# Dealing w_in's rows to partitions in sixteens, with the norm weights loaded element by element

## The chip, the cores and the metric

The kernel runs on the eight cores of one Trainium2 chip. Every core runs the same program on its own order of the tokens, with no exchange between cores. The metric is the device time in microseconds of the slowest core.

## The reference

One layer over 256 tokens of width 2048. What matters here is the head of it: the input is normalised, scaled per feature by `norm_g` and multiplied by one wide weight matrix that feeds every branch.

```python
D_MODEL = 2048; SEQ = 256; DEPTH = 1
...
h = rmsnorm(x, norm_g)                       # y = x * rsqrt(mean(x*x) + eps) * g
proj = h @ w_in                              # w_in: (2048, 13392) float32
(c_q, c_kv, k_rope, z_a, u_b, z_b, q_c, k_c, v_c, gate_lr, z_c, gates) = jnp.split(proj, ...)
...                                          # attention, pooling and gated linear attention branches
merged = jnp.sum(g * p, axis=2)
return x + merged @ w_out                    # then a final rmsnorm
```

The sum over the 2048 features of `h @ w_in` may be taken in any order, as long as the features of `h` that stand on a partition meet the same rows of `w_in` there.

## The kernel before

Each core owns 32 tokens and holds all 256, with its own last. It streams all weights, 162 MB in float32, through a ring of 22528 columns (float32) per partition. SyncE (SP in the profile) issues the two DMAs of x and then every weight DMA, in the order of the list `STREAM`; one DMA fills one slot of the ring. Before it issues slot s it waits on `slot_used` until TensorE is done with what lay there (`ROOM_AFTER[s]`). Of the first kind of slot, "a" (5184 columns of w_in for one k-tile of 128 features, 16 such slots), four fit into the ring, so SP issues four of them at once and the fifth only when TensorE has used the first. "g" slots (7184 columns) and "vc" slots (2 x 1024 columns) hold the other columns of w_in.

x lies in `x_tok` with the tokens on partitions, in two blocks of 128. ScalarE (ACT) sums its squares (lines 675 and 677), GpSimd makes the inverse root (939, 941), VectorE puts it on a diagonal (`rstd_diag`, 767). TensorE then multiplies 128 columns of x_tok as the stationary operand by that diagonal (379), which gives x transposed, features on partitions, one k-tile after the other. ScalarE (684) and VectorE (776) take the k-tiles out of PSUM in turns, scaled by `g_norm`, into `hT`; both wait on `gains_landed` first. TensorE goes on to the pooled x (388), zeroes some banks (404), and then runs stage "a" (411 to 423) over the 16 "a" slots. Ahead of stage "a" it also waits for `rows_landed`. A third use of x_tok as stationary operand comes late (607).

The small inputs are loaded by DMAs that ScalarE issues at the very start of its own instruction list, ahead of its first computation: constants, the gains (`gain`, 28 columns: 16 of norm_g, 12 others), rows, spread, positions, gate weights, mask (lines 665 to 671).

Of the kernel before, what the change touches and what calls it, by code (L numbers as in the profile page):

```python
# [29 lines left out]
P = 128  # L30
# [16 lines left out]
KT = D // P  # L47
# [126 lines left out]

def trunk_kernel(nc, x, positions, consts, mask, rows, spread, gains, gate_w, small_w, w_in, mla_w_uq, mla_w_ukT, mla_w_uv,
                 pool_w, w_branch, w_out, out):
    w_in_d = w_in.rearrange("(t p) n -> p t n", p=P)
    source = {
        "a": w_in_d[:, :, 0:A_COLS], "g": w_in_d[:, :, C_LR:C_LR + G_COLS],
        "vc": w_in_d[:, :, C_VC:C_VC + WIDTH],  # L180
# [8 lines left out]
    with ExitStack() as ctx:  # L189
        def sb(name, shape, dt=F32):  # L190
            return ctx.enter_context(nc.sbuf_tensor(name, shape, dt))[tuple(slice(None) for _ in shape)]

        def sem(name):
            return ctx.enter_context(nc.semaphore(name))


        ring = sb("ring", [P, RING])
        x_tok = sb("x_tok", [P, TB, D])
        h_all = sb("h_all", [P, KT * SEQ])
        hT = h_all.rearrange("p (k t) -> p k t", k=KT)  # L200
        h_own = sb("h_own", [P, KT, OWN])
# [27 lines left out]
        gain = sb("gain", [P, KT + 2 * LT + G_HEADS])  # L229
# [17 lines left out]
        coefT = sb("coefT", [P, TB, P])  # L247
# [3 lines left out]
        band_norm, causal_norm = sb("band_norm", [P, P]), sb("causal_norm", [P, TB, OWN])  # L251
# [17 lines left out]
        bank = [ctx.enter_context(nc.psum_tensor(f"bank{k}", [P, NCOL], F32))[:, :] for k in range(8)]  # L269
# [5 lines left out]
        gains_landed, pos_landed, gate_w_landed = (sem("gains_landed"), sem("pos_landed"), sem("gate_w_landed"))  # L275
# [32 lines left out]
        def group(j):  # L308
            return slice(j * OWN, (j + 1) * OWN)
# [6 lines left out]
        GLA_BANKS = (1, 2, 0, 3)  # L316
# [25 lines left out]
        def _(pe):  # L342
            mm = nc.tensor.matmul
# [30 lines left out]
            for a in range(KT // 2):  # L374
                if a >= 3:
                    pe.wait_ge((hT_even, hT_odd)[(a - 3) % 2], 2 * ((a - 3) // 2 + 1))
                for n in range(2):
                    for tb in range(TB):
                        last = mm(bank[a % 3][:, (2 * n + tb) * P:(2 * n + tb + 1) * P], x_tok[:, tb, (2 * a + n) * P:(2 * a + n + 1) * P],  # L379
                                  rstd_diag[:, tb, :], start=True, stop=True)  # L380
                last.then_inc(xT_ready, 1)

# [2 lines left out]
            for q in range(4):  # L385
                for n in range(4):
                    kt = 4 * q + n
                    last = mm(bank[3 + q][:, n * P:(n + 1) * P], x_tok[:, 1, kt * P:(kt + 1) * P], band_norm, start=True, stop=True)
                last.then_inc(pool_mixed, 1)

            def spread_rows(n):
# [13 lines left out]
            for kt in range(KT):  # L405
# [9 lines left out]
                for j in range(G4):  # L415
                    mm(bank[4][group(j), :].rearrange("p (s n) -> p s n", s=2), h_own[:, kt, :], w_z[:, 0:3:2, j * 256:(j + 1) * 256],  # L416
                       start=first, stop=end)
# [4 lines left out]
                for h in range(G_HEADS):  # L422
                    last = mm(bank[K_BANKS[h // 2]][:, h % 2 * SEQ:(h % 2 + 1) * SEQ], w[:, A_K + h * G_DK:A_K + (h + 1) * G_DK], hT[:, kt, :],  # L423
                              start=False, stop=end and h % 2 == 1)
# [37 lines left out]
            for n in range(2):  # L462
                for m in range(2):
                    for tb in range(TB):
                        last = nc.tensor.transpose(bank[n][:, (TB * m + tb) * P:(TB * m + tb + 1) * P],
                                                   c_tok[:, tb, (2 * n + m) * P:(2 * n + m + 1) * P], ident)
# [9 lines left out]
            for tb in range(TB):  # L476
                last = mm(bank[0][0:ROPE, tb * P:(tb + 1) * P], k_rope[:, tb].rearrange("p s f -> p (s f)"), ident, start=True, stop=True)
# [3 lines left out]
            for n in range(2):  # L481
                last = nc.tensor.transpose(bank[2][:, n * P:(n + 1) * P], pooled[:, n * P:(n + 1) * P], ident)
# [11 lines left out]
            for m in range(2):  # L494
                last = mm(bank[1][0:ROPE, (2 + m) * P:(3 + m) * P], q_rope[:, m].rearrange("p s f -> p (s f)"), ident, start=True, stop=True)
# [5 lines left out]
            for kt in range(2):  # L501
                for g in range(GROUPS):
                    last = mm(bank[2][group(g), 0:256], pooledT[:, kt, group(g)], w[:, 2 * g + kt, :], start=kt == 0, stop=kt == 1)
# [3 lines left out]
            for m in range(2):  # L507
                for j in range(G4):
                    last = mm(bank[m][group(j), :], qnT[:, m, group(j)], w[:, 2 * j + m, :], start=True, stop=True)
# [4 lines left out]
            for m in range(2):  # L514
                pe.wait_ge((q_lat_low, q_lat_high)[m], 1)
                for kt in range(LT):
                    last = nc.tensor.transpose(bank[(2, 0)[m]][:, kt * P:(kt + 1) * P], q_lat[:, m, kt * P:(kt + 1) * P], ident)
# [7 lines left out]
            for m in range(2):  # L525
# [6 lines left out]
                for j in range(G4):  # L532
                    last = mm(bank[1][group(j), part], ones[0:1, 0:OWN], mask_row, start=False, stop=True)
# [7 lines left out]
            for tb in range(TB):  # L541
                for m in range(2):
                    n = TB * tb + m
                    last = nc.tensor.transpose(bank[2][:, n * P:(n + 1) * P], probs[:, m, tb * P:(tb + 1) * P], ident)
# [4 lines left out]
            for n in range(2):  # L549
                for m in range(2):  # L550
                    kt = 2 * n + m
                    for tb in range(TB):
                        last = mm(bank[n][:, m * 2 * P:(m + 1) * 2 * P], c_tok[:, tb, kt * P:(kt + 1) * P],
                                  probsT[:, tb].rearrange("p m q -> p (m q)"), start=tb == 0, stop=tb == TB - 1)
# [5 lines left out]
            for m in range(2):  # L560
                for kt in range(LT):
                    for j in range(G4):
                        h = 2 * j + m
                        last = mm(bank[2][group(j), m * DV:(m + 1) * DV], mix_latT[:, kt, m * P + j * OWN:m * P + (j + 1) * OWN],
                                  w[kt // 2][:, kt % 2, h * DV:(h + 1) * DV], start=kt == 0, stop=kt == LT - 1)
# [9 lines left out]
            for h in range(G_HEADS):  # L575
                mm(bank[1 + h // 2][:, h % 2 * SEQ:(h % 2 + 1) * SEQ], w_gate[:, h * G_DK:(h + 1) * G_DK], lrT,
                   start=True, stop=True).then_inc(logit_ready, 1)
# [16 lines left out]
            for tb in range(TB):  # L594
                for h in range(G_HEADS):
                    last = mm(bank[QC_BANK][:, tb * P + h * OWN:tb * P + (h + 1) * OWN], k_dec[:, h, tb * P:(tb + 1) * P], q_dec[:, h, :],
                              start=True, stop=True)
# [3 lines left out]
            def mix(first_q, end_q):  # L601

                for q in range(first_q, end_q):
                    for n in range(4):
                        kt = 4 * q + n
                        for tb in range(TB):
                            last = mm(bank[GLA_BANKS[q]][:, n * P:(n + 1) * P], x_tok[:, tb, kt * P:(kt + 1) * P], coefT[:, tb, :],  # L607
                                      start=tb == 0, stop=tb == TB - 1)
                    last.then_inc(gla_mixed, 1)

            pe.wait_ge(coef_done, 1)
            pe.wait_ge(logit_done, G_HEADS)
            mix(0, 2)
            branch(1, yaT, 1, 2)
            mix(2, 4)
            pe.wait_ge(glaT_done, 4)
            project("vc", bank[VC_BANK], 256, lambda kt, j: glaT[:, kt, group(j)])
# [12 lines left out]
            for n in range(4):  # L630
                last = nc.tensor.transpose(bank[2 + n // 2][:, n % 2 * P:(n % 2 + 1) * P],
                                           merged.rearrange("p (h c t) -> p h t c", h=2, t=2)[:, n // 2, n % 2], ident)
# [4 lines left out]
            for k in range(SLOTS["out"][0]):  # L637
                w = slot("out", k)
                for t in range(2):
                    kt = 2 * k + t  # L640
                    for j in range(G4):
                        last = mm(bank[OUT_BANK][group(j), :], mT[:, kt % 4, group(kt // 4)], w[:, t, j * NCOL:(j + 1) * NCOL], start=False, stop=False)  # L642
                last.then_inc(slot_used, 1)
            for k in range(SLOTS["last"][0]):
                t, half = k // 2, k % 2
                w = slot("last", k)
                kt = KT - 2 + t
                for i in range(2):
                    j = 2 * half + i
                    last = mm(bank[OUT_BANK][group(j), :], mT[:, kt % 4, group(kt // 4)], w[:, 0, i * NCOL:(i + 1) * NCOL], start=False, stop=t == 1)  # L650
# [11 lines left out]
        def _(act):  # L662
            fn = nc.scalar.activation

            act.dma_start(const, consts).then_inc(const_landed, 16)
            act.dma_start(gain, gains).then_inc(gains_landed, 16)
            act.dma_start(row_in, rows).then_inc(rows_landed, 16)
            act.dma_start(spread_in, spread).then_inc(rows_landed, 16)
            act.dma_start(pos, positions).then_inc(pos_landed, 16)
# [6 lines left out]
            act.wait_ge(x_landed[1], 16)  # L676
            fn(h_all[:, D:2 * D], x_tok[:, 1, :], ACT.Square, accum_out=ssq_x[:, 1:2]).then_inc(x_ssq, 1)
            act.wait_ge(x_ssq, 2)
            act.wait_ge(gains_landed, 16)
            for a in range(0, KT // 2, 2):  # L680
                act.wait_ge(xT_ready, a + 1)
                for n in range(2):
                    kt = 2 * a + n
# [75 lines left out]
        def _(dve):  # L759
# [8 lines left out]
            v.tensor_scalar(band_norm, bandT, rstd_x[:, 1:2], None, ALU.mult).then_inc(band_done, 1)  # L768
            for tb in range(TB):
                v.tensor_scalar(causal_norm[:, tb, :], causal[:, tb, :], rstd_x[:, tb:tb + 1], None, ALU.mult).then_inc(causal_done, 1)  # L770
            dve.wait_ge(gains_landed, 16)
            for a in range(1, KT // 2, 2):
                dve.wait_ge(xT_ready, a + 1)
                for n in range(2):
                    kt = 2 * a + n
# [154 lines left out]
        def _(pool):  # L930
# [28 lines left out]
            def tt(o, i0, i1, op):  # L959
                step(g.tensor_tensor(o, i0, i1, op))  # L960

            _, a, part, t, r, turns = ang
            pool.wait_ge(pos_landed, 16)
            pool.wait_ge(const_landed, 16)
# [106 lines left out]
```

## Time and profile before

| | |
|---|---|
| median of three runs | 496.49 us (496.06 to 496.94) |
| the profiled execution: its time | 500.78 us |
| its span on the slowest core (core 6) | 498.6 us |
| spans of the eight cores | 494.0 to 498.6 us |
| busy share of TensorE, VectorE, ScalarE, GpSimd | 65%, 8%, 8%, 6% |
| share of the 16 DMA engines taken by queue q1 | 96.7% |

The profile is of one execution, on the slowest core. Its instruction rows name a source line, an engine, an operation and the tiles out<-in. q1 is the queue of the DMAs that SP issues, q10 that of the DMAs that ScalarE issues; both run on the same 16 DMA engines. A row of SPq or ACTq is the issuing of a DMA by that engine, not the transfer. PEld is TensorE's loading of the stationary operand.

### The profile page before, as it was taken

The page shows a single profiled execution, that of the slowest core. Times are in us where ns is not written, and L with a number is a line of the kernel's source. Part 1 is how long each engine was busy: PE and PEld are TensorE (multiplying, and loading weights), DVE is VectorE, ACT ScalarE, POOL GpSimd, SP SyncE. Part 2 cuts the span into 40 slices and gives each one's busy share as a digit, 9 for nine tenths or more (in the row PEclk, how much of TensorE's full clock was granted, in tenths as well). Part 3 has the DMA queues.
Part 4 walks back from the last instruction along what each step waited for, and adds up shares of the span by engine and source line. Part 5 has one row for each costly group of instructions (what it writes and reads, how often), then busy time and mean ns, then how long its engine had stood idle before and what let it go on. Part 6 is the DMA issues. An engine that isn't in the chain of part 4 may idle for free.

```text
span 498.1 us, 4907 instructions; the slowest of 8 cores (494.0 to 498.6 us)
## 1 busy us (share of the span) xinstructions
PE 326.2 (65%) x2256; PEld 149.2 (30%) x2256; DVE 39.4 (8%) x87; ACT 38.4 (8%) x71; POOL 30.8 (6%) x79
## 2 busy tenths in 40 slices
PE   0699999988795552725858254655679745556545
PEld 0665556644452210202323221111136411111001
DVE  0230000000003000000001000000611101010000
ACT  2300020000002000000020000000620000000000
POOL 0078400000001000000000000000000000000000
PEclk9989999989798795966879666567666856567786
DMA  8999999999999999999999999999999999999992
GB/s 231 322 337 327 328 334 330 343 336 345 324 343 337 330 347 342 329 338 346 341 328 353 331 344 339 335 343 330 330 345 318 329 335 345 338 329 346 341 313 110
DMA packets 13479, 162.99 MB, mean 327 GB/s; under 512 B 1529, under 2 KB 2942, under 8 KB 6542
## 3 DMA queue, kind: packets, MB, share of 16 engines
q1 hardware_dynamic: 12832, 162.27, 96.9%
q10 hardware_dynamic: 626, 0.40, 0.3%
q8 instruction: 17, 0.28, 0.2%
q14 instruction: 4, 0.03, 0.0%
HBM read 162.41 MB, written 0.26 MB: 327 GB/s over the span
## 4 chain that ended last, share of the span: by engine, by line
DMA 49%; PE 32%; issue 18%; ACT 1%; POOL 0%; SPq 0%; POOLq 0%; DVE 0%; DVEq 0%; ACTq 0%
DMA ring<-w_in_dram 38%; PE bank L411 6%; PE bank L423 5%; DMA ring<-mla_w_uv_dram 5%; PE bank L448 4%; DMA ring<-w_branch_dram 4%; PE bank L416 2%; DMA x_tok<-x_dram 2%; PE bank L379 2%; PE bank L359 2%; PE bank L421 1%; PE bank L395 1%; PE bank L414 1%; PE bank L412 1%; PE bank L607 1%
## 5 line engine op out<-in xcount | busy, mean ns | idle before, releaser
L448 PE MATMUL bank<-ring,h_own 128*32 128x512 f32 x384 | 71.3, 813 | 0.0
L442 PE MATMUL bank<-h_all,ring 128*16 128x256 f32 x32 | 14.1, 536 | 76.5 <-DMA ring<-w_in_dram 76.5
L411 PE MATMUL bank<-ring,h_all 128*128 128x512 f32 x64 | 38.9, 692 | 7.5 <-DMA ring<-w_in_dram 7.5
L642 PE MATMUL bank<-ring,h_all 128*32 128x512 f32 x112 | 20.8, 886 | 18.5 <-DMA ring<-w_out_dram 18.0
L423 PE MATMUL bank<-h_all,ring 128*128 128x256 f32 x128 | 31.9, 392 | 0.0
L448 PEld LDWEIGHTS bank<-ring,h_own 128*32 128x32 f32 x384 | 20.9, 147 | 35.2 <-issue 34.4
L442 PEld LDWEIGHTS bank<-h_all,ring 128*16 128x16 f32 x32 | 2.0, 102 | 86.5 <-DMA ring<-w_in_dram 81.1
L423 PEld LDWEIGHTS bank<-h_all,ring 128*128 128x128 f32 x128 | 23.0, 189 | 9.1 <-issue 6.6
L444 PE MATMUL bank<-ring,h_own 128*32 128x256 f32 x128 | 25.6, 551 | 0.0
L359 PE MATMUL bank<-ring,ycT 128*32 128x512 f32 x64 | 13.5, 988 | 12.1 <-DMA ring<-w_branch_dram 12.1
L379 PE MATMUL bank<-rstd_diag,x_tok 128*128 128x128 f32 x64 | 9.3, 319 | 16.5 <-DVE rstd_diag L767 16.5
L412 PEld LDWEIGHTS bank<-ring,h_all 128*128 128x128 f32 x64 | 13.4, 209 | 17.8 <-issue 17.8
L359 PE MATMUL bank<-ring,ybT 128*32 128x512 f32 x64 | 13.0, 952 | 6.9 <-DMA ring<-w_branch_dram 6.9
L416 PE MATMUL bank<-ring,h_own 128*32 128x512 f32 x128 | 17.4, 614 | 0.0
L359 PE MATMUL bank<-ring,h_all 128*32 128x256 f32 x128 | 11.5, 511 | 7.1 <-DMA ring<-w_in_dram 6.3
L359 PE MATMUL bank<-ring,yaT 128*32 128x512 f32 x64 | 11.9, 882 | 6.0 <-DMA ring<-w_branch_dram 6.0
L411 PEld LDWEIGHTS bank<-ring,h_all 128*128 128x128 f32 x64 | 11.3, 211 | 14.0 <-DMA ring<-w_in_dram 9.1
L379 PEld LDWEIGHTS bank<-rstd_diag,x_tok 128*128 128x128 f32 x64 | 9.1, 234 | 16.5 <-issue 16.5
L642 PEld LDWEIGHTS bank<-ring,h_all 128*32 128x32 f32 x112 | 3.8, 142 | 34.2 <-DMA ring<-w_out_dram 25.8
L955 POOL TENSOR_SCALAR scan_mem<-scan_mem 128x96 f32<-128x96 f32 x29 | 13.1, 452 | 2.5
L1011 POOL TENSOR_TENSOR zc<-zc,row_all 128x256 f32<-128x256 f32 x1 | 0.7, 727 | 187.8 <-ACT zc L727 187.8
L412 PE MATMUL bank<-ring,h_all 128*128 128x64 f32 x64 | 11.5, 264 | 0.0
(192 smaller groups left out, 258.6 us busy)
## 6 DMA issues: line engine op xcount, KB each, us to landing
ring<-w_in_dram SPq DMA_DIRECT2D x16, 3592.0 KB, 26.2
ring<-w_in_dram SPq DMA_DIRECT2D x16, 2592.0 KB, 20.7
ring<-w_branch_dram SPq DMA_DIRECT2D x12, 2048.0 KB, 25.7
ring<-w_out_dram SPq DMA_DIRECT2D x7, 2048.0 KB, 28.0
ring<-w_in_dram SPq DMA_DIRECT2D x8, 1024.0 KB, 23.7
ring<-mla_w_uq_dram SPq DMA_DIRECT2D x4, 768.0 KB, 22.7
x_tok<-x_dram SPq DMA_DIRECT2D x2, 1024.0 KB, 10.2
ring<-mla_w_ukT_dram SPq DMA_DIRECT2D x1, 2048.0 KB, 29.1
```

Of the source, the lines that this page charges most:

```text
L359: last = mm(dst[group(j), 0:width], stationary(kt, j), w[:, t, j * width:(j + 1) * width], start=kt == 0 and not opened, stop=kt == n * kt ...
L379: last = mm(bank[a % 3][:, (2 * n + tb) * P:(2 * n + tb + 1) * P], x_tok[:, tb, (2 * a + n) * P:(2 * a + n + 1) * P], rstd_diag[:, tb, :], ...
L395: mm(bank[ROW_BANK], spread_in, row_in[:, n * NCOL:(n + 1) * NCOL], start=True, stop=True).then_inc(rows_spread, 1)
L411: mm(bank[tb], tokens, w[:, LORA:2 * LORA], start=first, stop=end)
L412: mm(bank[OWN_BANK][:, KR_AT[tb]:KR_AT[tb] + ROPE], tokens, w[:, A_KROPE:A_ZA], start=False, stop=False)
L416: mm(bank[4][group(j), :].rearrange("p (s n) -> p s n", s=2), h_own[:, kt, :], w_z[:, 0:3:2, j * 256:(j + 1) * 256], start=first, stop=end)
L423: last = mm(bank[K_BANKS[h // 2]][:, h % 2 * SEQ:(h % 2 + 1) * SEQ], w[:, A_K + h * G_DK:A_K + (h + 1) * G_DK], hT[:, kt, :], start=False, ...
L442: mm(bank[LR_BANK][0:G_RANK, 0:SEQ], w[:, 0:G_RANK], hT[:, kt, :], start=first, stop=end)
L444: mm(bank[ZC_BANK][group(j), 0:256], h_own[:, kt, :], w[:, G_ZC + j * 256:G_ZC + (j + 1) * 256], start=first, stop=end)
L448: last = mm(bank[GATE_BANKS[n]][group(j), :], h_own[:, kt, :], w[:, at:at + NCOL], start=first, stop=end)
L642: last = mm(bank[OUT_BANK][group(j), :], mT[:, kt % 4, group(kt // 4)], w[:, t, j * NCOL:(j + 1) * NCOL], start=False, stop=False)
L955: step(g.tensor_scalar(o, i0, s0, None, op0))
```

## The change

Feature 16p + t now lies at partition p of k-tile t, where it was feature 128t + p. The view of w_in takes row 16p + t for partition p of slot t, x_tok is read with a step of 16 elements to match, and the 16 columns of norm_g are brought into the new order by 16 DMAs that each fill 16 columns of 8 partitions from one column of the DRAM tensor. The other 12 columns of `gain` come by one DMA as before. Both waits on `gains_landed` are raised to all 17 DMAs.

```diff
-    w_in_d = w_in.rearrange("(t p) n -> p t n", p=P)
+    w_in_d = w_in.rearrange("(p t) n -> p t n", p=P)
...
+        x_rows = x_tok.rearrange("p b (f k) -> p b k f", k=KT)
...
-                        last = mm(bank[a % 3][:, (2 * n + tb) * P:(2 * n + tb + 1) * P], x_tok[:, tb, (2 * a + n) * P:(2 * a + n + 1) * P],
+                        last = mm(bank[a % 3][:, (2 * n + tb) * P:(2 * n + tb + 1) * P], x_rows[:, tb, 2 * a + n, :],
...
-                    last = mm(bank[3 + q][:, n * P:(n + 1) * P], x_tok[:, 1, kt * P:(kt + 1) * P], band_norm, start=True, stop=True)
+                    last = mm(bank[3 + q][:, n * P:(n + 1) * P], x_rows[:, 1, kt, :], band_norm, start=True, stop=True)
...
-                            last = mm(bank[GLA_BANKS[q]][:, n * P:(n + 1) * P], x_tok[:, tb, kt * P:(kt + 1) * P], coefT[:, tb, :],
+                            last = mm(bank[GLA_BANKS[q]][:, n * P:(n + 1) * P], x_rows[:, tb, kt, :], coefT[:, tb, :],
...
-            act.dma_start(gain, gains).then_inc(gains_landed, 16)
+            act.dma_start(gain[:, KT:], gains[:, KT:]).then_inc(gains_landed, 16)
+            for a in range(KT // 2):
+                for b in range(2):
+                    c = 2 * a + b
+                    act.dma_start(gain[8 * c:8 * c + 8, 0:KT], gains[:, c:c + 1].rearrange("(b t) o -> b (t o)", t=KT), allow_slow_non_contiguous=True).then_inc(gains_landed, 16)
...
-            act.wait_ge(gains_landed, 16)
+            act.wait_ge(gains_landed, 16 * (KT + 1))
...
-            dve.wait_ge(gains_landed, 16)
+            dve.wait_ge(gains_landed, 16 * (KT + 1))
```

On ScalarE the change puts instructions ahead of others. This is the start of its list before the change; x16 in the next piece means sixteen in a row.

```order
L665 DMA const<-consts_dram 128x352
L666 DMA gain<-gains_dram 128x28
L667 DMA head_mem<-rows_dram 4x2560
L668 DMA head_mem<-spread_dram 4x128
L669 DMA pos<-positions_dram 128x3
L670 DMA w_gate<-gate_w_dram 16x512
L671 DMA mask_row<-mask_dram 1x256
L675 ACT_TABLE_LOAD
L675 ACTIVATE h_all,stat<-x_tok 128x2048
```

The same place after it.

```order
L666 DMA const<-consts_dram 128x352
L667 DMA gain<-gains_dram 128x12
L671 DMA gain<-gains_dram 8x16x1 x16
L672 DMA head_mem<-rows_dram 4x2560
L673 DMA head_mem<-spread_dram 4x128
L674 DMA pos<-positions_dram 128x3
L675 DMA w_gate<-gate_w_dram 16x512
L676 DMA mask_row<-mask_dram 1x256
L680 ACT_TABLE_LOAD
L680 ACTIVATE h_all,stat<-x_tok 128x2048
```

Sixteen DMAs now stand ahead of the five other small loads, of the table load and of the first square of x. No other engine's list changes its order.

## Rows read from the trace of the kernel before

**Rows 1.** The page: DMA share and rate in 40 slices; queues with packets, MB, share.

```profile
DMA  8999999999999999999999999999999999999992
GB/s 224 308 331 305 317 327 338 332 339 329 342 336 341 339 354 343 324 340 337 342 346 322 345 350 334 332 345 338 346 340 317 335 335 339 338 346 342 339 327 110
...
q1 hardware_dynamic: 12832, 162.27, 96.7%
q10 hardware_dynamic: 626, 0.40, 0.4%
```

**Rows 2.** SP's waits from 30 to 60 us: line, releaser, total us, times, longest.

```profile
SPq L335 <- PE bank L423: 52.8, 3, 39.2
```

**Rows 3.** The chain that ended last, 0 to 45 us: start, us, what.

```profile
12.94 2.01 ACT h_all L677 x2
...
16.85 10.13 PE bank L379 x64
26.98 3.57 PE bank L388 x32
...
41.88 1.92 PE bank L423 x8
```

**Rows 4.** DMA view, 43 to 48 us: busy share in 40 slices of 0.125 us.

```profile
DMA  9905009930000099999749000009893993545999
```

**Rows 5.** DMA issues of the whole span: count, KB each, median us to landing.

```profile
out_dram<-y_out SPq DMA_DIRECT2D x1, 128.0 KB, 1.9
gain<-gains_dram ACTq DMA_DIRECT2D x1, 14.0 KB, 13.1
pos<-positions_dram ACTq DMA_DIRECT2D x1, 1.5 KB, 24.0
```

**Rows 6.** DMA view, 15 to 20 us, then 17 to 18 us: packets, MB, share.

```profile
DMA packets 160, 1.56 MB, mean 312 GB/s; under 512 B 81, under 2 KB 85, under 8 KB 85
q1 hardware_dynamic: 80, 1.56, 94.9%
q10 hardware_dynamic: 80, 0.00, 0.9%
...
q1 hardware_dynamic: 12, 0.25, 70.9%
q10 hardware_dynamic: 12, 0.00, 0.6%
```

**Rows 7.** DMA view, 30 to 43 us.

```profile
DMA packets 226, 4.35 MB, mean 335 GB/s; under 512 B 16, under 2 KB 16, under 8 KB 16
```

**Rows 8.** Timeline of SP, 180 to 204 and from 367.68 us: start, us, what.

```profile
182.96 0.38 SPq L335 DMA_DIRECT2D ring<-pool_w_dram  x1
186.58 13.01 SPq L335 DMA_DIRECT2D ring<-mla_w_ukT_dram  x1
...
367.69 9.02 SPq L335 DMA_DIRECT2D ring<-w_in_dram  x1
```

**Rows 9.** DMA view, 206 to 208 us, where the 1 KB runs of pool_w pass.

```profile
q1 hardware_dynamic: 550, 0.69, 98.6%
```

**Rows 10.** Timeline of ScalarE, 0 to 21 us: start, us, what.

```profile
1.17 0.45 ACTq L666 DMA_DIRECT2D gain<-gains_dram  x1
...
3.83 0.37 ACTq L671 DMA_DIRECT2D mask_row<-mask_dram  x1
4.23 1.28 ACT L675 ACT_TABLE_LOAD   x1 [4.23 <-issue]
```

**Rows 11.** Lines 388 and 631 (631 reads its stationary operand with a step of 2): ns min/median/max.

```profile
L388 PEld LDWEIGHTS bank<-band_norm,x_tok x32: 192/192/192, 26.7 to 30.2; 128*128 128x128 f32 x32
...
L631 PE MATMUL bank<-const,h_all x4: 417/417/489, 451.2 to 451.9; 128*128 128x128 f32 x4
```

**Rows 12.** Windows: us, PE busy, PEld busy, ..., PEclk (granted clock), DMA share, GB/s.

```profile
451.15:452.00 0.85, 0.85 (x8) 0.73 (x4) 0.00 (x0) 0.11 (x1) 0.00 (x0) 0.50 1.04 347
51.00:103.00 52.00, 52.00 (x392) 29.95 (x392) 0.00 (x0) 4.04 (x6) 5.59 (x15) 1.00 1.00 331
```

## The prediction

> **What bounds the kernel now.** I read the page first. Queue q1, the weight stream, takes 96.7% of the 16 DMA engines and no slice but the first and the last falls below 9 tenths [rows 1]. So the time is that of the stream, plus whatever holds it still. One thing can hold it at the start: SP's waits. SP has issued x and four "a" slots and then waits 39.2 us until TensorE has used slot 0 [rows 2], so since about 4.6 us. That happens at 43.8 us, the end of the first line 423 in the chain (41.88 + 1.92) [rows 3]. The DMA view around it shows that the queue ran dry just then: empty stretches between 43.4 and 44.8 us and a few behind [rows 4]. The four prefilled slots and TensorE's first use of slot 0 meet almost exactly. From there on the stream is full again, 331 GB/s from 51 to 103 us at a share of 1.00 [rows 12]. This is the lever: each microsecond by which slot 0 is used later is a microsecond in which the 16 engines have nothing of q1 to do, and since they are full everywhere behind it, nothing makes it good. The chain up to slot 0 is x landed, second square at 12.94, transposes at 16.85, pooled x at 26.98, then stage "a" [rows 3].
>
> **The change part by part.**
>
> *The stream itself.* The w_in DMAs keep their number, bytes and run lengths (a row of 5184, 7184 or 1024 columns is still one contiguous run); only the address step between partitions grows from 53,568 to 857,088 bytes. No row shows such a step, so I take 0 and bound it: w_in is 2048 x 13392 x 4 = 109.7 MB, about 328 us at 335 GB/s [rows 7], so 1% of rate would be 3 us either way.
>
> *How many packets the gains become.* The packet counts tell how a DMA is cut. A slot of pool_w lands 8 runs of 1 KB on each partition, contiguous in the ring but apart in DRAM, and between 206 and 208 us they pass as 550 packets with 0.69 MB, mean 1.25 KB: one packet for each DRAM run, not one for each partition [rows 9]. By the same rule over all DMAs (runs plus one packet per engine used, for the semaphore) q1 should have 12,832 packets and q10 626, if the 4-partition loads use 4 engines, the mask one and the others 16; both are exactly the counts shown [rows 1]. A new gain DMA has 8 partitions and 16 single elements on each: 128 runs of 4 bytes on 8 engines, 16 + 1 packets on each. If each of them takes the same 8 engines, as I assume, those get 16 x 17 = 272 new packets. (Dealt over all 16 they would be 136 on each, and the sum below would come out some 7 us lower.) Before, one gain DMA gave 9 per engine.
>
> *How fast they pass beside the stream.* From 15 to 20 us the engines handled 80 packets of q1 and 80 of q10, though nearly all of q10's are tiny and those of q1 some 20 KB; in the single microsecond from 17 to 18 it is 12 and 12 [rows 6]. The two queues take turns packet by packet, so a tiny packet waits for a 20 KB one, about 1 us (5 us x 16 engines / 80). This is why 1.5 KB of positions took 24.0 us to land and the gains 13.1 [rows 5]. The Trainium skill ("DMA: Bandwidth & Descriptors", Queues, rings and completion order) says that an engine drains a packet of typically 9 to 17 descriptors from one ring before it switches; by that, the 17 packets of a gain DMA would go in one turn, 86 of q10's would be gone when the stream runs dry instead of 54, and the sum would be 541 rather than 543. The trace disagrees: turns that long would not leave equal counts in one microsecond.
>
> q1 has x (2 x 9 packets per engine) and four slots (4 x 9): 54 per engine until it is dry. Constants and the 12-column gains take 18 of q10's turns, so 36 of the 272 pass with it. Beside tiny packets the stream ran at 312 GB/s and without them at 335 [rows 6, 7]: 5 us x 7% / 5 turns = 0.07 us a turn, some 24 turns more than before, 1.7 us. The dry point moves from about 44.3 to 46 us.
>
> *ScalarE is stuck behind them.* The new DMAs are issued from ScalarE's own list, ahead of its squares. Their plain issue is 0.45 us each [rows 10], 7.2 us. But an issue can block: after pool_w's DMA (8 x 8 + 1 = 65 packets per engine) SP's next issue took 13.01 us where pool_w's own took 0.38, and an issue in the row of "vc" slots (17 packets per engine each) took 9.02 [rows 8]. So one DMA of 65 packets per engine is taken at once and 9 more are not: an issue returns when a limit somewhat above 65 allows it. I take 75; at twice 65 ScalarE would be free 3 us sooner, but the gains would then still be under way. ScalarE must push 9 + 9 + 272 + 2 + 2 + 9 + 2 = 305 packets on the fullest engine before the mask DMA, so it comes free when about 230 are gone. At 46 us 54 are gone; 176 remain and now pass alone.
>
> *Their rate alone* is shown nowhere. Nearest: 1 KB packets with nothing beside them, 550 in 2 us over 16 engines, 0.058 us each [rows 9]. Below: the issue time, 0.45 / 17 = 0.026 us [rows 10]. Above: the last store, 9 packets per engine in 1.9 us, 0.21 us each, fixed latency included [rows 5]. I take 0.058: 10.2 us (4.6 to 37). ScalarE is free at 56 us (51 to 83), where it was at 4.23.
>
> *From there.* Table load 1.28, one square 2.0 (x has long landed), then what it took from the second square to the first transpose, 16.85 - 12.94 = 3.9 [rows 3, 10]: 7.2 us. Transposes start at 63.4 instead of 16.85: **+46.5 us**. By then the remaining 75 packets (4.4 us at 0.058) have landed, so the raised waits on the gains and on `rows_landed` cost nothing on top; without that cover, at 0.21 us a packet, they would add some 6 us. Positions are late too, but GpSimd's angles have the whole of stage "a" to hide in.
>
> *Strided x.* 96 stationary loads (64 at 379, 32 at 388) lie on this path, 64 more at 607 where the ring is full behind them. At full clock a pair passes every 3.57 / 32 = 0.112 us with a load of 192 ns hidden under it [rows 3, 11]. Nearest row: step 2 (631) at a granted clock of 0.50, 4 matmuls in 0.85 us, 0.213 each [rows 11, 12]. That is less than twice 0.112 at half the clock, so step 2 costs nothing, and I take 0 for step 16 too; if step 16 doubled the pace, 96 x 0.112 = 10.8 us. The Trainium skill ("SBUF — State Buffer", the note on cachelines) says that an access which crosses to a new 16-byte line pays a penalty, so up to 4 fp32; by it the loads of step 16 would be slower and steps of 2 not, and the sum would be about 554 rather than 543. The trace, silent at step 16, does not contradict it.
>
> **The sum.** Slot 0 is used at 43.8 + 46.5 = 90.3 us, the stream stands from 46 to 90, and everything behind runs as before. The profiled execution of 500.78 us (span 498.6) would be 547; against the median of 496.5 it is **543 us**.
>
> **The rivals.**
> 1. *Slower alone*: packets of 4 bytes cost 0.1 to 0.21 us each. 556 to 575 us. For it: no row has such packets alone.
> 2. *Strided loads at half pace* (the cacheline rule's mechanism): 554 us. For: nothing at step 16. Against: the step-2 row.
> 3. *Elements gathered into one packet per partition*, so that the change isn't element by element: 2 packets per engine and DMA, 32 in all. ScalarE loses only 7.2 us, mostly hidden under x's landing, but the gains' 50 turns beside 20 KB packets still end near 44 us; hT starts there instead of 19: 521 us. Against: the pool packets.
> 4. *SP and ScalarE share what cuts the packets*, and SP's last two slots are held while ScalarE's are stuck. q1 runs dry near 26 us, ScalarE is free near 38, slots 2 and 3 come late but under the transposes: +28, 524 us. For: both ask for transfers on the same 16 engines. Against: SP's wait of 39.2 us says that all four slots were issued by 4.6 us, beside ScalarE's seven issues.
> 5. *Faster*: the new address step reads better from DRAM. It decides only if w_in's 109.7 MB, 328 us now, gain more than 46 us, which is 390 GB/s and more; the page's best slice is 354 [rows 1]. It would give 490 or so.
>
> **How the numbers follow.** Forecast as summed (537 to 556 us): 0.58. Rival 1: 0.13. Rival 2: 0.08. Rival 3: 0.07. Rival 4: 0.08. Rival 5: 0.02; small stalls with no net loss 0.01; between the cases 0.03. The range 518 to 570 leaves out the far side of rival 1, and rival 5. A measurement of this kernel tells about 0.2% (1 us) from no change. Faster 0.03, same 0.01, slower 0.96.
>
> **What the profile after would show.** Right: q10 with 626 + 16 x (128 + 8) = 2,802 packets; ScalarE's issues of 0.45 us at first and then of many us each; its table load near 56; transposes near 63; SP's first long wait about 86 us; a hole of some 44 us in the DMA line from 46; from 90 on a stream as before. Wrong: packets far fewer than 2,800 (rival 3); matmuls at 388 wider apart than 0.112 us (rival 2); SP issues of many us at 3 to 5 us (rival 4); a table load before 45 us, which would say that the issue doesn't block and gains alone set the start.

## The result, and the profile after

The changed kernel takes 545.41 us, median of six runs (544.57 to 547.5), against 496.37 us for the kernel before on the same chips: a ratio of 1.1005, 95% interval 1.0981 to 1.1029. The forecast was 543. An execution of any of these kernels now and then runs one to two per cent longer on the cores of one die, at a lower granted clock; the ratios leave such executions out. The profiled execution has a span of 543.1 us on its slowest core, core 7.

The page first, as in [rows 1]: busy share and rate of the DMA engines in 40 slices of 13.6 us, then the queues.

```profile
DMA  8991000999999999999999999999999999999993
GB/s 240 325 353 38 0 2 0 339 331 319 346 337 346 346 343 333 352 347 318 356 349 346 330 351 344 343 339 350 340 344 347 324 326 350 343 332 346 348 333 148
...
q1 hardware_dynamic: 12832, 162.27, 87.4%
q10 hardware_dynamic: 2802, 0.40, 0.5%
```

There is a hole of almost four slices, from about 43 to 94 us, and the stream behind it runs at the rate of before. The bytes of q10 are the same 0.40 MB; its packets are 2,802 instead of 626. SP's waits up to 120 us answer to [rows 2]:

```profile
SPq L336 <- PE bank L424: 109.4, 4, 89.0
```

The wait for slot 0 is 89.0 us where it was 39.2, 49.8 us more, and the medians differ by 49.0. So within a microsecond the whole change of the time is in that one wait. ScalarE's timeline shows the first part of it (start, us, what; compare [rows 10]). The second row is all 16 issues together, the next three are single ones among them.

```profile
1.17 0.45 ACTq L667 DMA_DIRECT2D gain<-gains_dram  x1
1.65 46.58 ACTq L671 DMA_DIRECT2D gain<-gains_dram  x16
...
8.39 13.97 ACTq L671 DMA_DIRECT2D gain<-gains_dram  x1
...
23.29 18.60 ACTq L671 DMA_DIRECT2D gain<-gains_dram  x1
...
45.40 0.68 ACTq L671 DMA_DIRECT2D gain<-gains_dram  x1
...
50.45 1.28 ACT L680 ACT_TABLE_LOAD   x1 [50.45 <-issue]
```

ScalarE issues almost freely for 8 us (only the fifth DMA takes longer, 3.07 us), is then held for 14 and 18.6 us, and from 45 us, with the stream dry, issues one DMA each 0.71 us. Its first computation starts at 50.45 instead of 4.23 us. The chain (start, us, what; compare [rows 3]) has the second part:

```profile
53.75 1.90 ACT h_all L682 x2
...
57.58 14.17 PE bank L380 x64
71.75 6.99 PE bank L389 x32
78.74 0.94 issue
79.68 4.71 PE bank L405 x6
84.38 2.01 PE bank L412 x2
...
91.63 1.93 PE bank L424 x8
```

Transposes and pooled x take 14.17 and 6.99 us, where they took 10.13 and 3.57.

The packets beside the stream, 12 to 40 us, then the packets without it, 44 to 46 us:

```profile
DMA packets 754, 9.46 MB, mean 338 GB/s; under 512 B 298, under 2 KB 298, under 8 KB 298
q1 hardware_dynamic: 505, 9.46, 99.2%
q10 hardware_dynamic: 249, 0.00, 0.5%
...
q10 hardware_dynamic: 563, 0.00, 15.5%
```

Half as many of q10 as of q1: 8 of the 16 engines take turns one to one and the other 8 have nothing of q10. Beside the stream an engine passes one 4-byte packet in (28 x 8 / 249) = 0.9 us; without it one in (2 x 8 / 563) = 0.028 us.

### The profile page after: what moved, and what is told of

The parts are those of the page before. It is cut to its first block, busy times and chain, and to the rows that moved or that the text cites. A ratio compares the mean times of both kernels' runs of the same rounds, so it can differ in the third digit from the quotient of the medians.

```text
span 543.1 us, 4923 instructions; the slowest of 8 cores (539.8 to 543.1 us)
## 1 busy us (share of the span) xinstructions
PE 335.5 (62%) x2256; PEld 161.8 (30%) x2256; DVE 39.7 (7%) x87; ACT 38.3 (7%) x71; POOL 31.1 (6%) x79
## 3 DMA queue, kind: packets, MB, share of 16 engines
q10 hardware_dynamic: 2802, 0.40, 0.5%
## 4 chain that ended last, share of the span: by engine, by line
DMA 46%; PE 25%; issue 16%; ACTq 9%; ACT 2%; SPq 1%; POOL 0%; POOLq 0%; DVE 0%; DVEq 0%
DMA ring<-w_in_dram 28%; ACTq L671 8%; DMA ring<-mla_w_ukT_dram 6%; DMA ring<-mla_w_uv_dram 5%; PE bank L412 4%; DMA ring<-mla_w_uq_dram 4%; PE bank L424 4%; DMA ring<-w_branch_dram 3%; PE bank L449 3%; PE bank L380 3%; PE bank L417 2%; PE bank L360 2%; PE bank L389 1%; SPq L336 1%; PE bank L396 1%
## 5 line engine op out<-in xcount | busy, mean ns | idle before, releaser
L449 PE MATMUL bank<-ring,h_own 128*32 128x512 f32 x384 | 72.1, 823 | 0.0
L443 PE MATMUL bank<-h_all,ring 128*16 128x256 f32 x32 | 15.2, 574 | 81.5 <-DMA ring<-w_in_dram 78.8
L380 PE MATMUL bank<-rstd_diag,x_tok 128*128 128x128 f32 x64 | 14.2, 398 | 57.6 <-DVE rstd_diag L772 57.6
L643 PE MATMUL bank<-ring,h_all 128*32 128x512 f32 x112 | 22.2, 934 | 16.2 <-DMA ring<-w_out_dram 15.7
L449 PEld LDWEIGHTS bank<-ring,h_own 128*32 128x32 f32 x384 | 21.3, 151 | 36.5 <-issue 36.1
L380 PEld LDWEIGHTS bank<-rstd_diag,x_tok 128*128 128x128 f32 x64 | 14.0, 311 | 57.5 <-issue 57.5
L445 PE MATMUL bank<-ring,h_own 128*32 128x256 f32 x128 | 27.6, 588 | 0.0
L413 PEld LDWEIGHTS bank<-ring,h_all 128*128 128x128 f32 x64 | 13.4, 210 | 17.5 <-issue 17.5
L417 PE MATMUL bank<-ring,h_own 128*32 128x512 f32 x128 | 18.2, 642 | 0.0
L360 PE MATMUL bank<-ring,ybT 128*32 128x512 f32 x64 | 10.4, 778 | 8.2 <-DMA ring<-w_branch_dram 8.2
L360 PE MATMUL bank<-ring,yaT 128*32 128x512 f32 x64 | 11.1, 830 | 6.6 <-DMA ring<-w_branch_dram 6.6
L608 PEld LDWEIGHTS bank<-coefT,x_tok 128*128 128x128 f32 x64 | 14.1, 311 | 2.5 <-issue 2.5
L608 PE MATMUL bank<-coefT,x_tok 128*128 128x128 f32 x64 | 14.5, 387 | 0.0
```

Source lines behind the costliest of these rows:

```text
L360: last = mm(dst[group(j), 0:width], stationary(kt, j), w[:, t, j * width:(j + 1) * width], start=kt == 0 and not opened, stop=kt == n * kt ...
L413: mm(bank[OWN_BANK][:, KR_AT[tb]:KR_AT[tb] + ROPE], tokens, w[:, A_KROPE:A_ZA], start=False, stop=False)
L443: mm(bank[LR_BANK][0:G_RANK, 0:SEQ], w[:, 0:G_RANK], hT[:, kt, :], start=first, stop=end)
L445: mm(bank[ZC_BANK][group(j), 0:256], h_own[:, kt, :], w[:, G_ZC + j * 256:G_ZC + (j + 1) * 256], start=first, stop=end)
L449: last = mm(bank[GATE_BANKS[n]][group(j), :], h_own[:, kt, :], w[:, at:at + NCOL], start=first, stop=end)
L608: last = mm(bank[GLA_BANKS[q]][:, n * P:(n + 1) * P], x_rows[:, tb, kt, :], coefT[:, tb, :], start=tb == 0, stop=tb == TB - 1)
```

## The experiments

**The delay without the small DMAs.** The dealing and the strided reads stay; the norm weights stand in the new order in DRAM.

```diff
-            act.dma_start(gain[:, KT:], gains[:, KT:]).then_inc(gains_landed, 16)
-            for a in range(KT // 2):
-                ...
+            act.dma_start(gain, gains).then_inc(gains_landed, 16)
...
-            act.wait_ge(gains_landed, 16 * (KT + 1))
+            act.wait_ge(gains_landed, 16)
```

> The changed kernel with its norm weights already in the new order in DRAM, so that one DMA of 28 columns loads all gains as in the kernel before; the dealing of w_in's rows and the reads of x with a step of 16 stay. Theory: the 49 us are the wait of ScalarE behind the 16 small DMAs (about 41 us) and the slower strided loads of x (7.5 us on the path before stage a, 0 at line 608). So this kernel should take 496.4 + 7.5 = 504, between 502 and 507 us, with the transposes at 16.9 us as before and SP's first slot-0 wait longer by some 8 us. Rival, the small DMAs alone cause all of it and the strided loads are hidden: 496. Rival, the new address step of w_in costs or gives something of its own: outside 502 to 507.

Measured: 505.43 us, ratio 1.0196 (1.0168 to 1.0224) to the kernel before, so 9.6 us (8.3 to 11.1) of the 49 remain. The transposes start at 15.2 us, 1.7 us sooner than expected, because x landed sooner in this execution (at 11.3 instead of 12.9 us). SP's wait for slot 0 ends at 51.2 instead of 43.8:

```profile
15.22 14.17 PE L380 MATMUL bank<-rstd_diag,x_tok 128*128 128x128 f32 x64 [15.22 <-DVE rstd_diag L768]
29.23 7.16 PE L389 MATMUL bank<-band_norm,x_tok 128*128 128x128 f32 x32
...
SPq L336 <- PE bank L424: 54.0, 2, 47.2
```

**The small DMAs without the dealing.** The kernel before; its norm weights stand in DRAM so that the same 16 DMAs put them where it needs them.

```diff
-            act.dma_start(gain, gains).then_inc(gains_landed, 16)
+            act.dma_start(gain[:, KT:], gains[:, KT:]).then_inc(gains_landed, 16)
+            for a in range(KT // 2):
+                ...  # the 16 DMAs of the change
```

> The kernel before (old dealing of rows, x read without a step) with its norm weights loaded by the 16 element-wise DMAs. Theory: ScalarE comes free at about 50 us and the transposes start near 57.6 instead of 16.9, no strided load: 496.4 + 41 = 537, between 534 and 541 us. Rival, the delay needs the new dealing too: below 530.

Measured: 535.27 us, ratio 1.0787 (1.075 to 1.0824), 39.0 us. SP's wait:

```profile
SPq L335 <- PE bank L423: 92.0, 3, 78.4
```

78.4 - 39.2 = 39.2 us. The two parts add up: 39.0 + 9.6 = 48.6 of 49.0.

**The address step of w_in alone.**

```diff
-    w_in_d = w_in.rearrange("(t p) n -> p t n", p=P)
+    w_in_d = w_in.rearrange("(p t) n -> p t n", p=P)
```

> The kernel before with only the view of w_in changed, so partition p of slot t takes row 16p + t and the address step between partitions is 857,088 bytes. It multiplies features by rows that do not belong to them. Theory: the address step costs nothing, 496 us within 1 us. Rival, the step is read more slowly or faster from DRAM: more than 1 us off, with the GB/s of the whole page moved the same way.

Measured: 496.18 us, ratio 1.0003 (0.9983 to 1.0023). For rows of 4 to 29 KB the step between partitions, 53,568 or 857,088 bytes, makes no difference that can be measured.

**The strided reads of x alone.**

```diff
+        x_rows = x_tok.rearrange("p b (f k) -> p b k f", k=KT)
...  # and x_rows for x_tok at lines 379, 388 and 607, as in the change
```

> The kernel before with only the reads of x_tok changed to a step of 16 elements at the three places. It multiplies features by rows of w_in that do not belong to them. Theory: each of the 96 loads ahead of stage a passes in 0.22 us instead of 0.11 once the clock is full, 7.5 us, all of it on the path, as SP has all four slots in flight and the ring runs dry: 504, between 502 and 506. The 64 at the late place cost 5 to 6 us there, hidden under the weight stream. Rival, the late place is on the path too: 509 or more. Rival, the slower pace after the change came from something else (the clock after a long idle): 496.

Measured: 504.46 us, ratio 1.0169 (1.0136 to 1.0202), 8.4 us. The same as with the dealing within the intervals, so the 9 us are the strided reads'. The late place costs nothing that shows, though its 64 matmuls are slower too (median 382 ns each instead of 275).

**Squares ahead of the small DMAs.** The loop of 16 DMAs is moved from ahead of `row_in` to behind the two squares.

```diff
             act.wait_ge(x_landed[1], 16)
             fn(h_all[:, D:2 * D], x_tok[:, 1, :], ACT.Square, accum_out=ssq_x[:, 1:2]).then_inc(x_ssq, 1)
+            for a in range(KT // 2):
+                ...  # the 16 DMAs
```

> The changed kernel with the 16 element-wise DMAs issued behind ScalarE's two squares instead of ahead of the other small loads. Theory: the DMAs still cannot drain before the stream's four slots have, so ScalarE is free and the gains are there only near 50 us; but x is transposed meanwhile, so hT starts at about 50 instead of 59.8 and everything behind comes 9 us sooner: 536, between 532 and 539 us. Rival, what matters is only that the squares were stuck behind the issues, and the gains themselves land early: near 505.

Measured: 534.62 us, ratio 1.077 (1.0722 to 1.0817). Its first transposes, then its ScalarE:

```profile
15.19 5.45 PE L380 MATMUL bank<-rstd_diag,x_tok 128*128 128x128 f32 x24 [15.19 <-DVE rstd_diag L772]
...
13.86 35.24 ACTq L682 DMA_DIRECT2D gain<-gains_dram  x13
50.65 1.57 ACT L689 ACTIVATE h_all<-bank,gain 128x256 f32<-128x256 f32 x4 [37.37 <-DMA gain<-gains_dram]
```

24 of the 64 transposes are done by 20.6 us; then TensorE waits for ScalarE to empty a bank of PSUM, and ScalarE waits for the gains till 50.65. So the order on ScalarE is worth 11 us of the 40 that the small DMAs cost (545.4 less the 505.4 without them); the rest hangs on when the last small packet lands.

**The stream waits for the gains.** One line on SP, ahead of the first weight slot.

```diff
+            sp.wait_ge(gains_landed, 16 * (KT + 1))
             for s, (name, k) in enumerate(STREAM):
```

> The changed kernel with one wait more: SP issues the first weight slot only when all gains have landed. Theory: the 4-byte packets then meet no 20 KB ones once x is in, and the 16 DMAs pass at about 0.7 us each; ScalarE is free near 22 us, the transposes start near 29 and slot 0 is used near 65 us instead of 93.6, while the four slots still land before that: 545 - 28 = 517, between 512 and 522 us. Rival, the DMAs are slow by themselves, whatever runs beside them: no faster than 540, or slower by the late start of the stream.

Measured: 515.19 us, ratio 1.0383 (1.0349 to 1.0416), 30 us faster than the changed kernel although the stream starts 18.4 us later. ScalarE and SP of this kernel:

```profile
1.64 16.01 ACTq L672 DMA_DIRECT2D gain<-gains_dram  x16
...
19.89 1.28 ACT L681 ACT_TABLE_LOAD   x1 [19.89 <-issue]
...
SPq L337 <- DMA gain<-gains_dram: 18.4, 1, 18.4
```

The 16 DMAs pass in 16.0 us where they took 46.6. Nothing about them differs but what runs beside them, so it is the stream that holds them; the equal packet counts say how, by turns with its 20 KB packets.

**One element-wise DMA over all partitions, last of the small loads.** The same 2,048 elements, 129 packets on each of 16 engines.

```diff
-            for a in range(KT // 2):
-                ...
+            act.dma_start(gain[:, 0:KT], norm_t.rearrange("t p -> p t"), allow_slow_non_contiguous=True).then_inc(gains_landed, 16)
```

> The changed kernel with the 16 element-wise DMAs made one DMA of 128 partitions by 16 single elements (a source with a step of 512 bytes), issued last of ScalarE's small loads. It puts 129 packets on each of 16 engines where the 16 DMAs put 272 on each of 8. Theory: a DMA of 129 packets per engine is taken at once with nothing queued behind it, so the squares run as early as in the kernel before; but its packets take turns with the stream, some 25 to 30 of them pass until the ring is full at 43 us and the other 100 behind that at 0.03 us, so hT starts at 46 to 47 us instead of 59.8: 545 - 13 = 532, between 527 and 536 us. Rival, the time was in the blocked issue alone: near 505.

Measured: 530.48 us, ratio 1.0702 (1.067 to 1.0734). Its packets from 12 to 38 us:

```profile
q1 hardware_dynamic: 466, 8.67, 98.2%
q10 hardware_dynamic: 465, 0.04, 1.3%
```

One to one again, now on all 16 engines, and the gains are there when hT starts at 44.64. ScalarE issued this DMA in 0.40 us and was not held at all. Against the kernel without small DMAs (505.43 us) that is 25 us of the 40. So the wait for the landing, without any blocked issue, already costs most of the time.

**Steps of 2, 4 and 8 elements.** The strided-read kernel with another step, one execution of each.

```diff
+        x_rows = x_tok.rearrange("p b (g f k) -> p b g k f", k=4, f=P)    # or 2, or 8
```

> The kernel before with x_tok read in steps of 2 elements at the three places (features do not meet their own rows of w_in). Theory by the step-2 row of before: no cost, 3.57 us for the 32 matmuls of the pooled x. Rival, any step costs: 7 us for them.

> The same with steps of 4 elements, 16 bytes. By the rule of 16-byte lines (Trainium skill, SBUF - State Buffer, the note on cachelines) a step up to 4 fp32 is free: 3.57 us for the 32 matmuls. Rival, the cost sets in once each element stands in a line of its own, that is at 4: 7 us for them.

> The kernel before with x_tok read in steps of 8 elements, 32 bytes (features do not meet their own rows of w_in). Theory: the cost of step 16 is there in full, 7 us for the 32 matmuls of the pooled x. Rival, it grows with the step and is about half here: 5 us.

The pooled x of the three (line, ns of one min/median/max) and, below each, its piece of the chain (start, us for the 32 matmuls). Step 2:

```profile
L389 PEld LDWEIGHTS bank<-band_norm,x_tok x32: 196/196/196, 26.3 to 29.9; 128*128 128x128 f32 x32
...
26.56 3.77 PE bank L389 x32
```

Step 4:

```profile
L389 PEld LDWEIGHTS bank<-band_norm,x_tok x32: 329/329/329, 31.2 to 38.4; 128*128 128x128 f32 x32
...
31.46 7.47 PE bank L389 x32
```

Step 8:

```profile
L389 PEld LDWEIGHTS bank<-band_norm,x_tok x32: 334/335/336, 31.5 to 38.9; 128*128 128x128 f32 x32
...
31.78 7.62 PE bank L389 x32
```

With contiguous reads it was 3.57 us, with step 16 it is 6.99. A step of 2 is all but free (0.2 us); the cost is there in full at 4 and does not grow behind it. The expectation that a step of 4, 16 bytes, would still be free is refuted. The edge lies between steps of 8 and of 16 bytes, which fits that two elements have to share 16 bytes; nothing in between was run. The single times, 495.7, 505.5 and 508.6 us, go with it; that step 8 is slower than 4 is not shown by one time each.

## Why the prediction was right, and what in it was wrong

The mechanism of the delay, the small packets' turns beside the stream, was right. That the time lay only 2.4 us above the forecast is luck: the transposes began 5.8 us sooner than forecast, and the strided reads, put at nothing, and a lower clock, not in the sum at all, cost 9.1. Step by step:

- **The lever.** Right, and the other kernels bear it out. SP's wait for slot 0, as the median of the eight cores, is 36.1 us before, 45.8 in the kernel with the strided reads alone, 46.0 without the small DMAs, 71.5 with one DMA, 75.7 with the squares first, 76.9 with the small DMAs alone and 86.5 in the changed kernel. The time less that wait is 458.4 to 459.4 us in the last six. Before it is 460.3. The profiled core of before, with 39.2 us, was the latest of its eight; the others waited 35.3 to 36.4 us and used slot 0 at 39 to 41 us, ahead of the dry point. So the four slots and the first use "meet almost exactly" on that core alone, and the others had a little to spare, 1.4 us by these sums.
- **Packets.** Right to the packet: 2,802, on 8 engines, taking turns one to one.
- **The dry point.** Predicted at 46 us, it lies at 42 to 43. The 0.07 us a turn that I charged is not there: the stream ran at 338 GB/s from 12 to 40 us beside the tiny packets, and in [rows 7] at 335 with almost none. I had read it from 5 us of [rows 6], too short a stretch.
- **The blocked issue.** Right in kind: issues of 14.0 and 18.6 us. Counting packets issued and packets started, these and the issue before them (3.07 us) returned with 70 to 90 per engine outstanding; I had taken 75. One fixed limit does not fit, though: the issue between the two long ones took 0.87 us with some 90 outstanding, so by what rule an issue is held stays open. Nor does the time hang on it alone: the one-DMA kernel blocks nothing and still loses 34 us, 25 of them by the gains' landing, at 44.6 us.
- **The rate alone.** Taken as 0.058 us a packet from 1 KB packets [rows 9]; it is 0.71 / 17 = 0.042, set by the issue, and the packets themselves pass in 0.028. ScalarE is free at 50.45 instead of 56.
- **From there to the transposes.** 7.1 us against 7.2. They start at 57.58, not 63.4: +40.7 instead of +46.5.
- **Strided x: the step that failed.** "So step 2 costs nothing, and I take 0 for step 16 too." Transposes and pooled x take 14.17 + 6.99 instead of 10.13 + 3.57 us, 7.5 us on the path; in the pooled x the pace of a matmul is 0.218 instead of 0.112 us. My nearest row said nothing about it: at step 2 two elements still share 16 bytes, and it was taken at a granted clock of 0.50, where matmuls pass every 0.213 us with loads of 196 to 226 ns; no run has a step of 16 at that clock. Nor was the load hidden at full clock, as I had read it: where it takes 4, 119, 137 and 143 ns longer (steps of 2, 16, 4 and 8), the pace grows by 6, 107, 122 and 127 ns. Rival 2 had the mechanism and gave 10.8 us as its price. That is too much, because it counts 0.112 us for all 96 matmuls, and the 64 transposes took 0.158 before (10.13 / 64). On the seven other cores of before the way from the first transpose to the zeroing is 13.4 to 14.0 us against 22.0 to 22.2 after, some 8.5 us more, which fits the 8.4 us of the kernel with the strided reads alone. The Trainium skill ("SBUF — State Buffer", the note on cachelines) has a penalty for each access that crosses to a new 16-byte line; steps of 4, 8 and 16 bear that out. Its figure that 4 fp32 can be strided for free is not borne out: step 4 pays in full, 7.47 us.
- **After the strided loads.** 1.6 us more, not foreseen: zeroing takes 4.71 instead of 4.20 and slot 0 9.2 instead of 8.0 us. The granted clock tells why: time x clock is 2.7 us for the zeroing both times and 6.1 and 5.9 us for slot 0. The kernel before, zeroing and slot 0; then the changed kernel (columns as in [rows 12]):

```profile
31.60:35.70 4.10, 4.10 (x7) 1.27 (x7) 0.00 (x0) 0.00 (x0) 3.43 (x9) 0.65 1.02 338
35.80:43.80 8.00, 8.00 (x49) 4.38 (x49) 0.00 (x0) 0.00 (x0) 6.67 (x16) 0.76 0.92 319
```

```profile
79.70:84.30 4.60, 4.60 (x6) 1.43 (x6) 0.00 (x0) 0.00 (x0) 3.79 (x10) 0.58 0.00 0
84.40:93.50 9.10, 9.10 (x49) 4.78 (x49) 0.00 (x0) 0.00 (x0) 2.83 (x8) 0.65 0.00 0
```

- **w_in's address step.** Taken as 0, and 0 within 0.2%.

The sum as measured: 40.7 + 7.5 + 1.6 = 49.8 us, less 0.1 at the seams. Rival 1 (packets of 0.1 us and more) and rival 3 (gathered packets) are refuted by the 0.042 us and the 2,802; rival 1's lower price was also mis-summed, as 176 packets at 0.1 us give 550, not 556. Rival 4 is refuted by SP's wait, which is 89.0 us long and so began at 4.6; rival 5 by the kernel with the address step alone.

What stays open is what brings the clock down behind the transposes. Zeroing and slot 0 together take about 10.5, 12.2 or 13.9 us on every core of every kernel here, and which of the three differs from core to core of one execution. Before it is 10.5 on seven cores and 12.2 only on the profiled one; after it is 10.6 on one, 12.2 on six and 13.9 only on the profiled one. In the kernels with contiguous x (before, small DMAs alone, address step alone) 19 of 24 cores have the shortest time and none the longest; in the six kernels with a step of 16 it is 7 and 12 of 48. So strided reads go with a lower clock more often than not, but not always, and nothing here varied the pace of TensorE by itself. The 1.6 us are the figure of two profiled cores.

## What to carry to other kernels

Count a small DMA in packets per engine, not in bytes: beside a stream of long rows each packet costs a turn, here about 1 us, so 8 KB of single elements became 40 us on the path. If the order of a small constant can be made before it reaches DRAM, do that (505 us here); if not, let it pass ahead of the stream (515 us), and do not queue it in front of an engine's own first computation. Before TensorE's stationary operand is read with a step, see whether two float32 elements still share 16 bytes, and see which clock the comparison row was taken at.

## What the runs showed of the hardware that I had not expected

- Two queues take turns packet by packet, at 465 to 466 in 26 us, even where one has 4 bytes and the other 20 KB; the long packets lose nothing by it that shows (335 to 338 GB/s beside the tiny ones, 335 with almost none).
- Without other traffic, element-wise DMAs of 8 partitions by 16 elements pass one in 0.71 us: the issue, 0.68 us against 0.45 for one of 128 rows, sets the rate, as the packets of a backlog pass in 17 x 0.028 = 0.48 us.
- Loading a 128x128 float32 stationary operand takes 192 ns read contiguously, 196 in steps of 2, 329 in steps of 4, 335 in steps of 8 and about 311 in steps of 16, and at full clock nearly the whole difference shows in the pace: 0.107 of 0.119 us a matmul in the pooled x at step 16.
